# A tenth weight load ahead of the experts, and four pieces of work in another order, in a two-layer trunk with 32 experts a layer

**Trace summary.** One profiled execution on the slowest core, in us unless ns is written; L12 is line 12 of the kernel. 1 busy time (PEld: TensorE's weight loads), 2 busy tenths in 40 slices (PEclk: granted clock), 3 DMA queues, 4 the chain that ended last, 5 costly groups with the idle time before them and its releaser, 6 DMA issues.

```text
span 1402.3 us, 25936 instructions
## 1 busy us (share of the span) xinstructions
PE 1098.3 (78%) x10870; PEld 635.5 (45%) x10870; DVE 324.3 (23%) x784; ACT 163.4 (12%) x389; POOL 95.1 (7%) x228
## 2 busy tenths in 40 slices
PE   6998988676666766769999999988676676676768
PEld 5884544343333433444444554454343443443433
DVE  1398132111111111112210451132111111111122
ACT  1215211000000000001010000021000000000001
POOL 0010011000000000000110000011000000000000
PEclk9999999889888888889999999999888888888899
DMA  9833759999999999999434334759999999999990
GB/s 365 324 120 149 316 215 427 429 428 429 429 428 429 429 429 428 429 418 344 156 132 168 120 121 181 307 226 427 429 428 429 429 429 428 429 428 429 429 419 38
DMA packets 56324, 474.72 MB, mean 339 GB/s; under 512 B 3832, under 2 KB 5880, under 8 KB 31456
## 3 DMA queue, kind: packets, MB, share of 16 engines
q1 hardware_dynamic: 55008, 469.27, 80.8%
q10 hardware_dynamic: 768, 2.57, 0.5%
q0 software_dynamic: 512, 2.36, 0.4%
HBM read 473.12 MB, written 3.16 MB: 340 GB/s over the span
## 4 chain that ended last, share of the span: by engine, by line
DMA 48%; PE 42%; DVE 6%; issue 1%; ACT 1%; SPq 1%; DVEq 0%; POOL 0%; ACTq 0%
DMA big<-in_moe_w_up_dram 48%; PE ps L557 12%; PE ps L774 10%; PE ps L580 10%; PE ps L548 2%; PE ps L538 1%; PE ps L791 1%; PE ps L715 1%; DVE big L1287 1%; PE ps L799 1%; SPq L450 1%; PE ps L731 0%; DVE big L1304 0%; DMA h<-in_x_dram 0%; DVE big L1268 0%
## 5 line engine op out<-in xcount | busy, mean ns | idle before, releaser
L774 PE MATMUL ps<-big,xT 128*32 128x256 f32 x4096 | 335.0, 499 | 172.1 <-DMA big<-in_moe_w_up_dram 169.7
L774 PEld LDWEIGHTS ps<-big,xT 128*32 128x32 f32 x4096 | 183.1, 142 | 318.4 <-issue 281.7
L1493 DVE SCALAR_TENSOR_TENSOR xT<-xT,ps 64x256 f32<-64x256 f32 x64 | 26.5, 413 | 707.8 <-ACT xT L1117 707.8
L557 PE MATMUL ps<-big,xT 128*128 128x512 f32 x416 | 182.8, 596 | 4.8 <-DVE big L1366 3.5
L791 PE MATMUL ps<-big,xT 128*32 128x256 f32 x2048 | 123.8, 382 | 58.1 <-DVE xT L1502 58.1
L557 PEld LDWEIGHTS ps<-big,xT 128*128 128x128 f32 x416 | 79.1, 192 | 99.0 <-issue 93.1
L791 PEld LDWEIGHTS ps<-big,xT 128*32 128x32 f32 x2048 | 60.0, 109 | 108.2 <-DVE xT L1502 75.2
L799 PE MATMUL ps<-xT 32*128 32x256 f32 x1024 | 73.3, 398 | 41.9 <-ACT xT L1128 41.9
L1117 ACT ACTIVATE xT<-ps 64x256 f32<-64x256 f32 x64 | 24.2, 378 | 599.6 <-PE ps L774 599.6
L799 PEld LDWEIGHTS ps<-xT 32*128 32x128 f32 x1024 | 49.5, 184 | 70.9 <-issue 70.9
L548 PE MATMUL ps<-xT,big 128*128 128x256 f32 x320 | 73.8, 394 | 1.2 <-ACT xT L989 1.2
(11 more groups left out here) (192 smaller groups left out, 674.5 us busy)
## 6 DMA issues: line engine op xcount, KB each, us to landing
big<-in_moe_w_gate_dram SPq DMA_DIRECT2D x64, 2048.0 KB, 33.4
big<-in_moe_w_up_dram SPq DMA_DIRECT2D x64, 2048.0 KB, 37.9
big<-in_moe_w_down_dram SPq DMA_DIRECT2D x64, 2048.0 KB, 39.2
big<-in_od_w_in_dram SPq DMA_DIRECT2D x12, 2048.0 KB, 11.7
big<-in_ev_w_in_dram SPq DMA_DIRECT2D x6, 2048.0 KB, 20.9
big<-in_ple_w_gate_dram SPq DMA_DIRECT2D x4, 2048.0 KB, 33.5
big<-in_od_w_out_dram SPq DMA_DIRECT2D x4, 2048.0 KB, 7.9
big<-in_ev_w_out_dram SPq DMA_DIRECT2D x2, 2048.0 KB, 13.7
```

The lines of the kernel that those rows point to most:

```text
L557: ins = nc.tensor.matmul(b, xT[:, k, t * P:(t + 1) * P], w[:, k, :], start=k == 0, stop=k == KD - 1)
L774: ins = nc.tensor.matmul(ps[TOK * i:TOK * i + TOK, 5, 0:2 * P].rearrange("p (b n) -> p b n", b=2), xe[:, k, :], w[i // 2][:, k, i % 2], st ...
L1493: ve.scalar_tensor_tensor(out=t2, in0=t2, scalar=1.0, in1=u2, op0=ALU.add, op1=ALU.mult).then_inc(gated_done, by)
```

**Starting point.**

| what | value |
|---|---|
| time, median of 3 runs | 1406.61 us (1403.38 to 1407.6) |
| the profiled execution's own time | 1404.11 us |
| its span in the profile | 1402.3 us |
| TensorE matmuls busy | 1098.3 us (78%) |
| VectorE, ScalarE, GpSimd busy | 324.3, 163.4, 95.1 us |
| chain that ended last | DMA 48%, TensorE 42%, VectorE 6% |
| idle of TensorE before the gate and up matmuls (L774) | 172.1 us, 169.7 of it ended by a weight load |
| moved over the span | 474.72 MB, mean 339 GB/s |

**Task.**

```python
def reference(x, p, ...):
    h = x
    for i in range(DEPTH):                               # DEPTH = 2
        hn = rms_norm(h, mix_norm_g[i])
        ...                                              # mixer of the layer
        h = h + mix
        h = h + hier_moe(rms_norm(h, ffn_norm_g[i]), moe_w_group[i], moe_w_expert[i],
                         moe_w_gate[i], moe_w_up[i], moe_w_down[i])
        e = rms_norm(p[i] @ ple_w_up[i], ple_norm_g[i])  # the embedding rows
        h = h + e * jax.nn.sigmoid(h @ ple_w_gate[i])
    return h

def hier_moe(x, w_group, w_expert, w_gate, w_up, w_down):
    ...                                                  # top-1 group, top-2 expert in it
    for e in range(N_EXPERTS):                           # 32
        hid = jax.nn.silu(xf @ w_gate[e]) * (xf @ w_up[e])
        out = out + combine[:, e:e + 1] * (hid @ w_down[e])
```

**Patch.** One more load per layer, the gate weights of expert 3, goes into slot 6 (`spare_landed`) as soon as the last reader of that part of the arena is done. Its slot in the normal turn is left out once. The embedding rows, which live in slot 6, are made behind the fifth expert on TensorE, ScalarE, VectorE and GpSimd, and the load of their gain vector `pleg` moves there too. The gather for expert 0 is issued ahead of the branch on TensorE, the shares of the experts (`weighed`) are computed behind the first transpose on VectorE, and `v1` is made ahead of the logits. The squares of the embedding rows are written to `sig` and counted by a new semaphore.

```diff
+SPARE = RING
+EARLY = 5
...
+AHEAD = (GATE, DEPTH)
...
+def own_turns(l, kind, j):
+
+    return turns(l, j) - l * ((kind, j) == (GATE, 0))
...
-    moe = lambda l: ([f"ffnT{l}_00", f"ffnT{l}_01", f"up{l}_00", f"up{l}_01", f"ffnT{l}_10", f"ffnT{l}_11",
-                      f"route{l}_0", f"route{l}_1", f"up{l}_10", f"up{l}_11", f"count{l}"]
-                     + [f"acc{l}_{q}" for q in range(QUARTERS)])
+    moe = lambda l: ([f"ffnT{l}_00", f"ffnT{l}_01", f"route{l}_0", f"ffnT{l}_10", f"ffnT{l}_11", f"route{l}_1", f"count{l}"]
+                     + [f"acc{l}_{q}" for q in range(QUARTERS)] + [f"up{l}_{t}{n}" for t in range(2) for n in range(2)])
...
-    jobs += ["v0"] + [f"logit{t}_{c}" for t in range(NT) for c in range(4)] + ["v1"]
+    jobs += ["v0", "v1"] + [f"logit{t}_{c}" for t in range(NT) for c in range(4)]
...
+                if l:
+                    full(sync, "rout_11")
+                else:
+                    full(sync, "pv1")
+                sync.dma_start(held(SPARE, KD, BLK), eg[l][:, AHEAD[1], :, :]).then_inc(spare_landed, 16)
                 for e in range(DEPTH, DEPTH + 2):
                     for kind in range(3):
-                        expert_read(l, kind, e - DEPTH)
-                        expert(l, kind, e, e % DEPTH)
+                        if (kind, e) != AHEAD:
+                            expert_read(l, kind, e - DEPTH)
+                            expert(l, kind, e, e % DEPTH)
...
-            tokens(["v0"], slot(arrived("v"), KD, BLK))
+            tokens(["v0", "v1"], slot(arrived("v"), KD, BLK))
...
-            tokens(["v1"], slot("v", KD, BLK), 1)
...
-                pe.wait_ge(pT_loaded, 16)
...
+                def embedding():
+
+                    pe.wait_ge(pT_loaded, 16)
+                    for t in range(NT):
+                        for half in range(2):
+                            embed(t, half)
+                    for name in (f"up{l}_01", f"up{l}_10", f"up{l}_11"):
+                        taken(pe, name)
+
+                def settled(b):
+
+                    pe.wait_ge(bank_free[b], max(TURN[j] for j in JOBS[:next_job[0]] if BANK[j] == b))
+
                 pe.wait_ge(route_loaded, 16)
-                turn_rows(0)
-                for half in range(2):
-                    embed(0, half)
-                turn_rows(1)
-                for t in range(NT):
+                for t in range(NT):
+                    turn_rows(t)
                     route(t)
-                for half in range(2):
-                    embed(1, half)
...
-                def weights(kind, n, j):
-
-                    pe.wait_ge(weights_landed[j][kind], 16 * turns(l, j) + 16 + n * 16)
+                def weights(kind, n, j, e=None):
+
+                    if (kind, e) == AHEAD:
+                        pe.wait_ge(spare_landed, 16 * (l + 1))
+                        return held(SPARE, KD, BLK)
+                    if (kind, j) == (GATE, 0) and e != 0:
+                        n = n - 1
+                    pe.wait_ge(weights_landed[j][kind], 16 * own_turns(l, kind, j) + 16 + n * 16)
                     return held(EXPERT_SLOTS[l][j][kind], *((KF, D) if kind == DOWN else (KD, BLK)))
...
-                    for e in range(2):
-                        one(e, 0, e, e == 0)
-                    with pe.Fori(0, (NE - 2) // DEPTH) as it:
+                    for e in range(EARLY):
+                        one(e, e // DEPTH, e % DEPTH, e)
+                    embedding()
+                    with pe.Fori(0, (NE - EARLY) // DEPTH) as it:
                         for j in range(DEPTH):
-                            one(it * DEPTH + 2 + j, it + (2 + j) // DEPTH, (2 + j) % DEPTH)
+                            one(it * DEPTH + EARLY + j, it + (EARLY + j) // DEPTH, (EARLY + j) % DEPTH)
...
-                pe.wait_ge(info_ready, l + 1)
-                for name in (f"up{l}_11", f"count{l}", f"up{l}_01", f"up{l}_10"):
-                    taken(pe, name)
                 for q in range(QUARTERS):
                     begin(f"acc{l}_{q}")
                     pe.sem_inc(bank_full[BANK[f"acc{l}_{q}"]], 1)
+                for b in (4, 6, 7):
+                    settled(b)
+                taken(pe, f"count{l}")
+                pe.wait_ge(first_pick, l + 1)
+                gather(None, UNITS)
+                pe.wait_ge(info_ready, l + 1)
                 count = pe.value_load(most[0:1, l:l + 1], min_val=0, max_val=S)
                 at = next_job[0]
                 pe.br_cond(count < TOK + 1, on_true=f"narrow{l}", on_false=f"wide{l}")
                 with nc.body(f"narrow{l}", valid_engines=[pe.engine]):
-                    pe.wait_ge(first_pick, l + 1)
-                    gather(None, UNITS)
                     experts(step)
...
-            copy_out("v0", v_t[:, 0, :], bank("v0"))
+            for t in range(NT):
+                copy_out(f"v{t}", v_t[:, t, :], bank(f"v{t}"))
...
-            copy_out("v1", v_t[:, 1, :], bank("v1"))
...
-                for t in range(NT):
-                    for half in range(2):
-                        name = f"up{l}_{t}{half}"
-                        full(act, name)
-                        a(sc.activation(ple[:, t, half * 512:(half + 1) * 512], bank(name), ACT.Copy))
-                        emptied(name, sc.activation(bank(name), bank(name), ACT.Square,
-                                                    accum_out=nrm[:, 4 + 2 * t + half:5 + 2 * t + half]))
+                def embedding():
+
+                    act.wait_ge(gu_full, units(l, DEPTH) + UNITS)
+                    for n in range(2 * NT):
+                        t, half = divmod(n, 2)
+                        copy_out(f"up{l}_{t}{half}", ple[:, t, half * 512:(half + 1) * 512], bank(f"up{l}_{t}{half}"))
+                    for n in range(2 * NT):
+                        t, half = divmod(n, 2)
+                        taken(act, f"up{l}_{t}{half}")
+                        if n >= 2:
+                            act.wait_ge(ple_squared, 2 * NT * l + n - 1)
+                        sc.activation(sig[:, half, :], ple[:, t, half * 512:(half + 1) * 512], ACT.Square,
+                                      accum_out=nrm[:, 4 + n:5 + n]).then_inc(ple_squared, 1)
+
...
-                    with act.Fori(0, NE) as e:
+                    with act.Fori(0, EARLY) as e:
+                        for take in (tanh, take_share, take_y):
+                            take(units(l, e) + UNITS, UNITS)
+                    embedding()
+                    with act.Fori(EARLY, NE) as e:
                         for take in (tanh, take_share, take_y):
                             take(units(l, e) + UNITS, UNITS)
...
-                dve.wait_ge(rexp_ready, l + 1)
...
+                def weighed():
+
+                    dve.wait_ge(rexp_ready, l + 1)
...
-                    for name in (f"up{l}_01", f"up{l}_11"):
-                        taken(dve, name)
+                    dve.wait_ge(ple_squared, 2 * NT * (l + 1))
...
                     turn_narrow(0)
+                    weighed()
+                    with dve.Fori(0, EARLY) as e:
+                        hidden_narrow(e)
+                        turn_narrow(e + 1)
                     scaled()
-                    with dve.Fori(0, NE - 1) as e:
+                    with dve.Fori(EARLY, NE - 1) as e:
                         hidden_narrow(e)
                         turn_narrow(e + 1)
                     hidden_narrow(NE - 1)
...
-                pool.wait_ge(h_ready, NT * (3 * l + 1))
-                pool.dma_start(pleg, ple_norm_g[l:l + 1, :].to_broadcast([P, D])).then_inc(pleg_loaded, 16)
...
                 def rstd():
+                    pool.wait_ge(gu_full, units(l, DEPTH) + UNITS)
+                    pool.dma_start(pleg, ple_norm_g[l:l + 1, :].to_broadcast([P, D])).then_inc(pleg_loaded, 16)
...
-                    rstd()
                     pool.wait_ge(wgt_ready, l + 1)
                     weigh(0, pick_units(l, 0) + UNITS, UNITS)
-                    with pool.Fori(1, NE) as e:
+
+                    def picked_and_weighed(e):
                         pool.wait_ge(picked_full, pick_units(l, e))
                         pick_rows(e, iota[:, 1:1 + TOK], done(l, e) + UNITS, UNITS)
                         pool.wait_ge(share_full, units(l, e))
                         weigh(e, pick_units(l, e) + UNITS, UNITS)
+
+                    with pool.Fori(1, EARLY + 1) as e:
+                        picked_and_weighed(e)
+                    rstd()
+                    with pool.Fori(EARLY + 1, NE) as e:
+                        picked_and_weighed(e)
```

More of the change, by code:

```diff
@@ L137, in banks_of @@
     for l in range(2):
-        fixed |= {f"up{l}_00": 5, f"up{l}_01": 6, f"up{l}_10": 7, f"up{l}_11": 4, f"count{l}": 5, f"route{l}_0": 0,
+        fixed |= {f"up{l}_00": 5, f"up{l}_01": 6, f"up{l}_10": 7, f"up{l}_11": 5, f"count{l}": 5, f"route{l}_0": 0,
                   f"route{l}_1": 1}
@@ L288, in trunk @@
```

(73 more changed lines are left out.)

**Estimate beforehand.** The prediction took the weight stream (4.9 us a load at 428 GB/s) to bound the kernel while the experts run. It summed 9.8 + 4.9 + 2.6 - 2.4 - 1.0 = 13.9 us, so 1392.7 us, range 1385 to 1400.

**Outcome.** About level: a run takes 0.26% less time than it did.

The changed kernel takes 1402.27 us (median of 9 runs, 1397.46 to 1403.58) against 1406.02 us for the kernel before (9 runs). The ratio is 0.9974, with a 95% interval of 0.9964 to 0.9984: faster by about 3.7 us, where 13.9 us were forecast. The time lies outside the forecast range of 1385 to 1400 us.

A forecast was written before the change was run, and what follows sets the result against it.

The forecast's parts named there:

- Taking the embedding out of the routing brings almost nothing, and a lower clock costs about 0.5 us a layer: Routing and expert 0: removing the embedding matmuls gains almost nothing; expert 0 may run slower, 1.0 us over both layers.
- The second tile of v ahead of the logits gives 4.9 us: Layer 0 alone, before the output projection: v fills an idle TensorE stretch, so the projection starts 4.9 us earlier.
- The tenth load gives 4.9 us a layer: Weight stream ahead of expert 0's first slot release: one more load fits the idle queue, 9.8 us over both layers.
- The gain vector in the full stream costs 1.2 us a layer: Weight stream during the experts: the 0.5 MB broadcast to 128 partitions now shares it, costing 2.4 us over both layers.
- Issuing the first gather ahead of the branch gives 1.3 us a layer: End of routing: the gather's 2.09 us wait was only for the branch; gain 2.6 us over both layers.
- The embedding behind the fifth expert does not starve the stream: Behind the fifth expert: the embedding costs TensorE 7 to 14 us, but about 20 us of loads are already released.
- The way to 1412 us: Late embedding work holds expert 5 over 30 us per layer, the stream runs dry, gains vanish; slower given chance 0.04.

**Why the forecast of 1392.7 us was wrong.**

**The main cause.** The change took the embedding matmuls out of the routing, and those had kept TensorE busy between its waits. Without them its granted clock fell from 1.00 to 0.50 (2.4 to 1.2 GHz) during the routing, where before it had held 1.00 up to the first gather. The second transposes, the second routing product, the count and the first gather then ran at half speed (eight transposes took 1.95 us instead of 1.04 us, the gather 1.94 us instead of 1.07 us), on the path that releases the first weight slot. Filling the gaps of the changed kernel's routing with eight matmuls a layer that nobody reads held the clock at 1.00 and brought it from 1402.3 to 1389.1 us (ratio to the kernel before 0.9885 against 0.9974, 12.5 us). The loss does not come from the new order of routing and transposes, since the filled kernel has the same order. And in the old order less work made the kernel slower: the kernel before, with layer 1's embedding matmuls cut from 512 columns to 8, took 3.4 us more (2.1 up or down), and its clock fell about 8 us earlier. The Trainium skill, "TensorE: Matmul & The Clock Gate", Part 1, says that a gate sets the clock by how busy the engine has been and that an idle one is at half rate. The trace agrees: it shows the two levels, 0.50 and 1.00, and the fall in the kernel whose TensorE was busy 8.4 us of 15, where before it had been busy 13.25 us of 15.

Point by point:

- *Taking the embedding out of the routing brings almost nothing, and a lower clock costs about 0.5 us a layer.* This is the step that failed. Forecast, with the earlier gather, was a way from the output projection's last block to the first released load (the first weight load that waits until expert 0 has read its slot) of 37.6 us in layer 0 and 49.6 us in layer 1. Measured were 40.7 and 56.0 us: 9.5 us of the missing gain. The forecast asked whether the matmuls delayed the critical chain (they hardly did), and not what clock the chain would run at without them. It had put the low clock on expert 0 alone, and there it cost little more than before: its gate and up took 5.94 us instead of 6.47 us in layer 0 and 6.58 us instead of 5.35 us in layer 1. The clock of 0.79 that it read for 175 to 190 us in the kernel before was a mean of two levels, and the routing and the count had run at the high one:

```profile
180.00:182.00 2.00, 0.32 (x3) 0.21 (x2) 1.39 (x9) 0.71 (x3) 0.00 (x0) 1.00 0.00 0
182.00:184.00 2.00, 1.07 (x16) 0.45 (x16) 0.41 (x2) 0.00 (x0) 0.00 (x0) 0.89 0.03 8
184.00:186.00 2.00, 1.34 (x16) 0.65 (x20) 1.01 (x5) 0.00 (x0) 1.03 (x3) 0.50 0.00 0
```

- *The second tile of v ahead of the logits gives 4.9 us.* It did. From the start of v to the projection the profiled pair took 22.95 us before and 17.83 us after, 5.1 us less, and the projection followed the logits with no wait. About 1.6 us of it are clock: behind the logits v1 had taken 8.58 us at a mean clock of 0.81, and in one piece with v0 it takes half of 13.90 us. With v1 put back behind the logits the kernel took 1407.3 us, 5.0 us more by the medians and 6.7 us by the ratios, 2.5 up or down.
- *The tenth load gives 4.9 us a layer.* Nearly: without it the changed kernel took 7.4 us more (3.2 up or down), and in the traces it was worth 4.2 and 3.5 us. A likely reason for less, which no run tested by itself, can be seen behind the restart. Before, a gate and an up load were released together, 10 us of transfers for 4 us of wait to the next release; now the gate load is already there, and expert 0 releases one load alone. In the changed kernel's windows the rate stays at 303 to 369 GB/s in three of the four windows from 188 to 196 us (last column, GB/s):

```profile
186.00:188.00 2.00, 1.81 (x44) 0.97 (x36) 0.81 (x3) 0.43 (x2) 0.00 (x0) 1.00 0.39 90
188.00:190.00 2.00, 1.25 (x24) 0.81 (x28) 1.46 (x4) 0.33 (x1) 0.96 (x3) 1.00 0.83 303
190.00:192.00 2.00, 1.35 (x28) 0.83 (x20) 0.00 (x0) 0.38 (x1) 0.00 (x0) 1.00 0.98 418
192.00:194.00 2.00, 2.00 (x44) 1.07 (x40) 0.00 (x0) 0.00 (x0) 0.00 (x0) 1.00 1.09 369
194.00:196.00 2.00, 2.00 (x44) 1.23 (x40) 0.00 (x0) 0.00 (x0) 0.00 (x0) 1.00 0.84 319
```

  From the first released load to 198 us, with 428 GB/s as full, 2.5 us are lost, against 1.6 us for the kernel before up to 202 us: 0.9 us more, and in layer 1 about 1 us more. The Trainium skill, "DMA: Bandwidth & Descriptors", under "Where the ~2 µs actually goes", says that a semaphore wait happens on the issuing sequencer before dispatch. The trace agrees: the second load is issued at 190.74, when expert 0's down is done, 4.2 us after the first.
- *The gain vector in the full stream costs 1.2 us a layer.* Not settled. Leaving it out in layer 1 changed the ratio from 0.9885 to 0.9884, with intervals of 0.0017 on either side. In all the late work cost more than this term: with nine loads the changed kernel's stream took 3.0 and 1.4 us longer than before. In layer 0, 1.1 us of that is a single hitch, in which three experts took 45.2 us instead of 44.06 us. The changed kernel had one like it, the kernel with the filled gaps had none, and what made it is open. Together the two streams brought 3.3 us (1.2 and 2.1), where 7.4 us (9.8 less 2.4) were forecast.
- *Issuing the first gather ahead of the branch gives 1.3 us a layer.* The 2.09 us of issue are gone from its wait, but the count and the gather ran at half speed. From the start of the count to expert 0 the changed kernel took 5.76 us in layer 0 and 5.78 us in layer 1, where the kernel before took 5.40 and 5.19 us. With the clock held by the filled gaps it was 4.19 us in both, 1.2 and 1.0 us less than before, so the term itself was nearly right. Over the whole way from the projection to expert 0 the filled kernel was 0.95 and 0.43 us shorter than before.
- *The embedding behind the fifth expert does not starve the stream.* Right: its matmuls took 7.13 us, expert 5 began 9.4 us after expert 4's last matmul had started, and the stream moved 415 to 431 GB/s there. The way to 1412 us did not open.

In the profiled pair: 13.9 us forecast, less 9.5 us in the routings, less 4.1 us in the streams, plus 1.9 us of lead that was there before the values began (scatter, which the change did not make), less 0.8 us at the end of layer 0 (last expert's gate and up at 6.13 us instead of 5.38 us), leaves 1.4 us; the spans differ by 1.6 us. The medians of nine runs differ by 3.7 us, so one pair of executions bears these parts only within about 2 us.

**What to carry to other kernels.**

Before you take TensorE work out of a stretch of short matmuls and waits, look at the granted clock there and ask what keeps it up: work that seems to hide behind another engine may be what lets the critical matmuls run at full speed. If the work must go, try to put matmuls without a reader into the gaps and measure; here eight in each layer were worth three times the gain of the whole change. A load that is fetched ahead shortens a bound stream by nearly its own time, but it also leaves fewer loads released together when the stream restarts.

**What the hardware showed that was not expected.**

- Filling the routing did more than restore it: expert 0's gate and up ran in 3.66 us in both layers, where the kernel before had 6.47 and 5.35 us. The kernel before had this loss all along.
- Where the clock falls varies between executions of the same code. In the kernel with v1 put back, whose layer 1 is that of the changed kernel, the profiled execution needed 51.8 us from the projection to the first released load of layer 1 (880.21 to 932.05) where the changed kernel needed 56.0 us; its second routing product took 1.95 us and not 3.60 us. Its ten times spread over 8 us (1401.8 to 1409.92). The four of the filled kernel spread over 1 us (1388.7 to 1389.67), but five of the filled kernel without layer 1's gain vector load over 4.7 us (1385.63 to 1390.28), so that filling makes the times steadier is not shown.
- The matmuls that kept the clock up were of constants, an identity times a constant block.
